# The recurrence's inverse in two steps a level and seven steps a round, with the state's chain first in each step

## The edit

A level now takes two steps. In the first, X is the product with the whole matrix (the level's blocks are not cut out beforehand) and, behind it, Tt is transposed into a bank of its own; VectorE masks X to the level's blocks together with the diagonal, and ScalarE copies the transposition. In the second step one product gives the new Tt, which ScalarE copies; there is no subtraction, since the matrix is kept negative with a diagonal of ones. GpSimd adds that diagonal once a tile and masks no level. `first` and `second` take seven steps instead of eleven and ten, with two products sharing a bank pair in the first step and in the last. In each step the chain's part comes first, then `second`, then `first`. The gate's product and the turning of y move into a fifth program, `late`, one round behind `norm`, and there are twelve rounds. D, two of the products and a part of y move to the upper halves of banks 4 and 5, y and QS get buffers of their own.

```diff
@@ -176,9 +176,9 @@
     masks = []
     for l in range(6):
         m = 1 << l
-        masks.append((t // (2 * m) == s_ // (2 * m)) & ((t // m) % 2 == 1) & ((s_ // m) % 2 == 0))
-    masks += [t > s_, s_ > t, s_ >= t]
-    c["masks"] = np.concatenate([x.astype(f) for x in masks] + [-masks[-1].astype(f), (t == s_).astype(f)], 1)
+        masks.append((t // (2 * m) == s_ // (2 * m)) & ((s_ // m) % 2 == 1) & ((t // m) % 2 == 0) | (t == s_))
+    masks += [s_ > t, s_ >= t, t == s_]
+    c["masks"] = np.concatenate([x.astype(f) for x in masks] + [-(t > s_).astype(f), -(s_ >= t).astype(f)], 1)
...
 
-def chunks(first, second, chain, norm):
+def chunks(first, second, chain, norm, late):
+
 
     at = lambda f, t: f(t) if 0 <= t < 8 else iter(())
-    for t in range(11):
-        together(at(first, t), at(second, t - 1), at(chain, t - 2), at(norm, t - 3))
+    for t in range(12):
+        together(at(chain, t - 2), at(second, t - 1), at(first, t), at(norm, t - 3), at(late, t - 4))
...
-            def inverse(t, l):
+            def level_x(t, l):
 
                 z = t % 2
-                b = 2 * z
-                wait_pair(b, [pr_pool["lv", t, l]])
-                crossed(b, lambda c, q, j: (Ll[z][l % 2][lo(c), lo(2 * j + q)], Tt[z][lo(c), lo(2 * j + q)])).then_inc(*pr_pe("X", t, l))
-                emptied(b, pr_act["X", t, l])
-                yield
-                wait_pair(b)
-                crossed(b, lambda q, c, j: (T_[z][lo(q), lo(2 * j + c)], Xb[z][lo(q), lo(4 * c + j)])).then_inc(*pr_pe("N", t, l))
-                emptied(b, pr_dve["N", t, l])
-                yield
-                if l < 5:
-                    turn(t, l)
-                    yield
-
-            def turn(t, l):
+                wait_pair(2 * z)
+                crossed(2 * z, lambda c, q, j: (L_[z][lo(c), lo(2 * j + q)], Tt[z][lo(c), lo(2 * j + q)])).then_inc(*pr_pe("X", t, l))
+                emptied(2 * z, pr_dve["Y", t, l])
+                wait_all(pe, free[7])
+                for j in range(4):
+                    m = pe.tr(Bk[7][:, 128 * j:128 * j + 128], Tt[z][:, 128 * j:128 * j + 128], ident)
+                m.then_inc(*pr_pe("turn", t, l - 1))
+                free[7] = [pr_act["turn", t, l - 1]]
+
+            def level_t(t, l):
+
                 z = t % 2
-                b = 2 * z
-                wait_pair(b)
-                for j in range(4):
-                    m = pe.tr(Bk[b][:, 128 * j:128 * j + 128], Tt[z][:, 128 * j:128 * j + 128], ident)
-                m.then_inc(*pr_pe("T", t, l))
-                emptied(b, pr_act["T", t, l])
+                wait_pair(2 * z, [pr_act["turn", t, l - 1]])
+                crossed(2 * z, lambda q, c, j: (T_[z][lo(q), lo(2 * j + c)], Yb[z][lo(q), lo(4 * c + j)])).then_inc(*pr_pe("T", t, l))
+                emptied(2 * z, pr_act["T", t, l])
 
             def first(t):
                 z = t % 2
                 b = 2 * z
                 wait_pair(b, [el_dve["rho", 3], el_dve["kht", 3], el_dve["kap", 3], el_dve["bet", 3]])
-                products(b, t, KAP, BET).then_inc(*pr_pe("l", t))
-                emptied(b, pr_dve["l", t])
-                yield
-                wait_pair(b)
-                products(b, t, KHT, KAP).then_inc(*pr_pe("x", t))
+                products(b, t, KAP, BET)
+                products(b, t, KHT, KAP, 1).then_inc(*pr_pe("lx", t))
                 emptied(b, pr_dve["x", t])
                 yield
                 wait_pair(b, [load["vt", t // 2]])
                 straight(b, lambda c, q, j: (Xb[z][lo(c), lo(4 * q + j)], VT[lo(c), t, lo(2 * j + q)])).then_inc(*pr_pe("xv", t))
                 emptied(b, pr_act["xv", t])
                 yield
-                wait_pair(b, [pr_pool["lv", t, 0], load["masks"]])
-                straight(b, lambda c, q, j: (Ll[z][0][lo(c), lo(2 * j + q)], ident64[lo(c), :])).then_inc(*pr_pe("N", t, 0))
-                emptied(b, pr_dve["N", t, 0])
-                yield
-                turn(t, 0)
+                wait_pair(b, [pr_pool["L", t], load["masks"]])
+                straight(b, lambda c, q, j: (L_[z][lo(c), lo(2 * j + q)], ident64[lo(c), :])).then_inc(*pr_pe("N", t))
+                emptied(b, pr_dve["N", t])
                 yield
                 for l in (1, 2):
-                    yield from inverse(t, l)
-
-            def side(t, key):
-
...
+                    level_x(t, l)
+                    yield
+                    level_t(t, l)
+                    yield
+
+            def rows(t, n):
+
...
+            def received(t, key):
+
+                wait_pair(4)
+                products(4, t, BET if key == "ab" else KHT, RHO, 1).then_inc(*pr_pe(key, t))
+                emptied(4, pr_dve[key, t])
 
             def second(t):
                 z = t % 2
                 b = 2 * z
-                beside = {0: "tok", 2: "tok2", 3: "ab", 5: "ak"}
-                n = 0
-                for l in (3, 4, 5):
-                    for _ in inverse(t, l):
-                        if n in beside:
-                            side(t, beside[n])
-                        n += 1
-                        yield
+                level_x(t, 3)
+                rows(t, 0)
+                yield
+                level_t(t, 3)
+                rows(t, 1)
+                yield
+                level_x(t, 4)
+                rows(t, 2)
+                received(t, "ab")
+                yield
+                level_t(t, 4)
+                yield
+                level_x(t, 5)
+                yield
+                level_t(t, 5)
+                received(t, "ak")
+                yield
                 wait_pair(b, [pr_act["tok", t, 0]])
                 crossed(b, lambda c, q, j: (KTk[lo(c), lo(2 * j + q)], Tt[z][lo(c), lo(2 * j + q)])).then_inc(*pr_pe("P", t))
-                emptied(b, pr_act["P", t])
-                yield
-                wait_pair(b)
-                straight(b, lambda c, q, j: (Tt[z][lo(c), lo(2 * j + q)], Xv[z][lo(c), lo(4 * q + j)])).then_inc(*pr_pe("Q", t))
+                straight(b, lambda c, q, j: (Tt[z][lo(c), lo(2 * j + q)], Xv[z][lo(c), lo(4 * q + j)]), 1,
+                         [pr_pe["P", t]]).then_inc(*pr_pe("PQ", t))
                 emptied(b, pr_act["Q", t])
                 yield
 
...
@@ -1426,19 +1422,18 @@
                     m.then_inc(*ch_pe("U", n))
                     emptied(4, ch_dve["U", n])
                     yield
-                    yield
-                    wait_all(pe, free[4] + [pr_act["tok", t, 1], pr_act["tok", t, 2]])
+                    wait_pair(4, [pr_act["tok", t, 1], pr_act["tok", t, 2]])
                     for j in range(4):
                         for q in range(2):
-                            pe.mm(Bk[4][lo(q), lo(j)], NB[z][lo(c), lo(2 * j + q)], U_[z][lo(c), lo(4 * q + j)], True, False)
+                            pe.mm(Bk[4][lo(q), lo(4 + j)], NB[z][lo(c), lo(2 * j + q)], U_[z][lo(c), lo(4 * q + j)], True, False)
                         for q in range(2):
-                            m = pe.mm(Bk[4][lo(q), lo(j)], KH[z][lo(c), lo(2 * j + q)], VT[lo(c), t, lo(2 * j + q)], False, True)
+                            m = pe.mm(Bk[4][lo(q), lo(4 + j)], KH[z][lo(c), lo(2 * j + q)], VT[lo(c), t, lo(2 * j + q)], False, True)
                     m.then_inc(*ch_pe("D", n))
-                    free[4] = [ch_dve["D", n]]
+                    emptied(4, ch_dve["D", n])
                     yield
                     yield
 
-                wait_pair(6, [pr_dve["ab", t], pr_dve["ak", t]])
+                wait_all(pe, free[6] + [pr_dve["ab", t], pr_dve["ak", t]] + free[5])
                 for j in range(4):
                     for k in range(2):
                         for c in range(2):
...
                 free[6] = [ch_out["y", t]]
-                free[7] = [ch_dve["y", t]]
+                free[5] = [ch_dve["y", t]]
                 yield
 
             def norm(t):
-                for _ in range(6):
-                    yield
+                yield from (None,) * 7
+
+            def late(t):
+                yield from (None,) * 3
                 wait_all(pe, free[6] + [load["gate_up"], xg_done["xg"]])
                 pe.mm(Bk[6], XG[0:96, 128 * t:128 * t + 128], UPS[0:96, :], True, True).then_inc(*mm_done("gate_up", t))
                 free[6] = [gn_dve["out", t]]
                 yield
-                pe_turn(pe, ("mr", t), Y3, 4, [gn_dve["out", t]], Banks([7]), lambda j0: tr_act["mr", t, j0])
-
-            chunks(first, second, chain, norm)
+                yield
+                pe_turn(pe, ("mr", t), Y3, 4, [gn_dve["out", t]], Banks([6]), lambda j0: tr_act["mr", t, j0])
+                yield
+                yield
+
+            chunks(first, second, chain, norm, late)
 
...
@@ -2287,50 +2285,43 @@
 
         def dve_chunks(dve):
 
-            def masked(key, t, dst, b, mask, waits):
-                wait_all(dve, [pr_pe[key, t]] + waits)
```

(69 more changed lines are left out.)

## The program it belongs to

```python
def _rwkv7_scan(r, w, k, v, kk, b):
    # (B,S,H,N) float32; state (B,H,N_v,N_k)
    def step(state, inp):
        r_t, w_t, k_t, v_t, kk_t, b_t = inp
        sa = jnp.einsum('bhij,bhj->bhi', state, kk_t)
        state = (state * w_t[:, :, None, :]
                 - sa[..., None] * b_t[:, :, None, :]
                 + v_t[..., None] * k_t[:, :, None, :])
        y = jnp.einsum('bhij,bhj->bhi', state, r_t)
        return state, y
...
mean = jnp.mean(y, axis=-1, keepdims=True)
var = jnp.mean(jnp.square(y - mean), axis=-1, keepdims=True)
yn = ((y - mean) * lax.rsqrt(var + GN_EPS)).reshape(B, S, D_RWKV)
yn = yn * gn_w.astype(f32) + gn_b.astype(f32)
bonus = jnp.sum(rh * kh * r_k.astype(f32), axis=-1, keepdims=True) * vh
out = (yn + bonus.reshape(B, S, D_RWKV)) * g
```

## Where the time went without the edit

| | us |
|---|---|
| median of three runs | 2633.89 |
| profiled execution | 2630.39 |
| its span | 2628.4 |
| TensorE busy in the span | 2449.9 (93%) |
| VectorE, ScalarE, GpSimd busy | 1045.3, 805.8, 331.3 |
| first product of the recurrence starts at | 1527.90 |

### Profiler output for the unedited kernel

One profiled execution on the slowest core, in us unless ns is written; L12 is line 12 of the kernel. 1 busy time (PEld: TensorE's weight loads), 2 busy tenths in 40 slices (PEclk: granted clock), 3 DMA queues, 4 the chain that ended last, 5 costly groups with the idle time before them and its releaser, 6 DMA issues.

```text
span 2628.4 us, 40186 instructions
## 1 busy us (share of the span) xinstructions
PE 2449.9 (93%) x17336; PEld 1936.2 (74%) x17336; DVE 1045.3 (40%) x1819; ACT 805.8 (31%) x1477; POOL 331.3 (13%) x347
## 2 busy tenths in 40 slices
PE   7899989999999998999899988877989999999997
PEld 6776768987565477876688867766778888888885
DVE  6225551221242226106525525553743434343436
ACT  4124442322332215216534433322522222212121
POOL 1200011120101200000000033430310000001013
PEclk9999999999999999999989988987999999999998
DMA  4111111222003333100111210003221111111103
GB/s 156 32 52 39 38 49 64 69 85 102 0 1 101 113 111 115 49 1 1 27 57 33 63 53 4 4 35 136 97 73 49 49 49 48 49 48 49 48 25 128
DMA packets 108736, 151.10 MB, mean 57 GB/s; under 512 B 13680, under 2 KB 70128, under 8 KB 108304
## 3 DMA queue, kind: packets, MB, share of 16 engines
q1 hardware_dynamic: 101120, 121.27, 14.4%
q0 software_dynamic: 7440, 27.27, 2.7%
HBM read 121.25 MB, written 27.26 MB: 57 GB/s over the span
## 4 chain that ended last, share of the span: by engine, by line
PE 83%; DVE 7%; ACT 4%; issue 3%; DMA 1%; POOL 1%; SPq 0%; DVEq 0%; ACTq 0%; POOLq 0%
PE PS L101 78%; PE PS L104 5%; DVE R L71 1%; DVE A L63 1%; DVE RAWS L63 1%; DVE Wr L63 1%; ACT Wr L97 1%; POOL A L63 1%; ACT W L97 1%; DVE W L63 1%; DVE Ar L63 1%; ACT C L97 0%; DMA RAWS<-w_in 0%; ACT A L97 0%; DVE C L68 0%
## 5 line engine op out<-in xcount | busy, mean ns | idle before, releaser
L101 PE MATMUL PS<-Wr,Ar 128*128 128x512 f32 (+2 forms) x3072 | 717.1, 391 | 12.6 <-DVE Ar L63 5.7
L101 PEld LDWEIGHTS PS<-Wr,Ar 128*128 128x128 f32 x3072 | 568.5, 191 | 132.4 <-ACT C L97 9.5
L101 PE MATMUL PS<-Ar,Wr 128*128 128x512 f32 (+1 forms) x2592 | 608.3, 396 | 3.6 <-DVE Ar L63 3.6
L101 PEld LDWEIGHTS PS<-Ar,Wr 128*128 128x128 f32 (+1 forms) x2592 | 492.9, 191 | 109.5 <-DVE Ar L63 4.0
L101 PE MATMUL PS<-Wr,Rr 128*128 128x512 f32 x1536 | 350.6, 389 | 0.0
L63 DVE TENSOR_TENSOR Wr<-RAWS,Wr 128x1024 fp32r<-128x1024 f32 (+2 forms) x150 | 179.4, 1204 | 415.7 <-ACT Wr L97 414.1
L101 PEld LDWEIGHTS PS<-Wr,Rr 128*128 128x128 f32 x1536 | 288.4, 188 | 59.8
L97 ACT ACTIVATE Wr<-RAWS 128x1024 fp32r<-128x1024 f32 (+2 forms) x150 | 154.3, 1039 | 411.7 <-PE PS L101 349.9
L63 DVE TENSOR_TENSOR R<-PS,R 128x512 f32<-128x512 f32 x256 | 171.1, 687 | 129.7 <-PE PS L101 129.7
L97 ACT ACTIVATE R<-PS 128x512 f32<-128x512 f32 (+3 forms) x128 | 70.1, 556 | 414.1 <-PE PS L101 229.8
L101 PE MATMUL PS<-A 64*64 64x64 f32 (+2 forms) x4192 | 157.9, 241 | 26.3 <-DVE A L63 15.5
(11 more groups left out here) (123 smaller groups left out, 2002.1 us busy)
## 6 DMA issues: line engine op xcount, KB each, us to landing
RAWS<-w_in SPq DMA_DIRECT2D x36, 512.0 KB, 4.4
RAWS<-w_ffn_up SPq DMA_DIRECT2D x32, 512.0 KB, 4.1
RAWS<-w_ffn_down SPq DMA_DIRECT2D x32, 512.0 KB, 3.5
RAWS<-w_in_first SPq DMA_DIRECT2D x25, 512.0 KB, 4.3
weights_kept<-C POOLq DMA_DIRECT2D x32, 256.0 KB, 2.3
RAWS<-w_out SPq DMA_DIRECT2D x16, 512.0 KB, 5.3
C<-weights_kept SPq DMA_DIRECT2D x32, 256.0 KB, 2.6
x_kept<-R POOLq DMA_DIRECT2D x16, 512.0 KB, 2.9
```

Of the source, the lines that this page charges most:

```text
L101: return self.e.matmul(out, l, r, start=start, stop=stop) if self.e else self.none
```

## Forecast, written ahead of the run

TensorE was taken to hold the recurrence, with waits and half clock beside its work. Gains of 20, 13, 4 and 2 us, against 1 to 3 us for an added round, made 37 us: 2597 us, range 2580 to 2614.

## Measured

New time over old: 0.9868, so faster.

The changed kernel took 2599.78 us (median of four runs, 2596.04 to 2605.27) against 2634.46 us for the kernel before beside it: a ratio of 0.9868 with a 95% interval of 0.985 to 0.9886, 34.7 us less, clear of the interval. Executions of one kernel spread over some 3 to 11 us, and a trace shows one of them.

The account below looks back on a forecast made before the run.

Parts of the forecast that it names:

- the sum: Over the whole recurrence: gains of 20, 13, 4 and 2 us, against 1 to 3 us for a twelfth round, together 37 us.
- A full round of 29 us: TensorE in the recurrence before the change: some 29 us a full round, from waits and half clock, not only work.
- The work at full clock, 22.5 to 23.5 us: TensorE's matmuls, transposes and gate product in a round: unchanged, 23.5 us at full clock, nearer 22.5 where neighbours overlap.
- What goes are the waits between a level's dependent steps: TensorE in the levels: waits between dependent steps, each an idle 0.7 us when alone, go; seven steps instead of eleven.
- the 4 us of the sum: First round, alone at half clock: loses four dependent steps but keeps the products, a gain of 4 us.
- Two rounds without the chain or the normalization, from 27 to 20.5 us, 13 us: Two rounds in which chain and normalization do not run: each falls from about 27 to 20.5 us, a gain of 13 us.
- Five full rounds from 29 to 25 us, 20 us: The five rounds with all programs: each falls from 29 to 25 us, a gain of 20 us.
- The waits left for ScalarE's copies at the end of a round, 2 to 3 us: Last step of a round: three copies stand in line on ScalarE, leaving 2 to 3 us of waits a round.
- The rival, gaps that hold the clock at half through the rounds: TensorE gaps from state waits and shared banks hold half clock through half the rounds: four of 40 us, 2680 us; slower 0.05.

## Review

### Why the time came as predicted, and the sum did not

The main cause, about half of the 34.7 us gained: in the kernel before, the normalization of an older tile stood on VectorE ahead of a mask that TensorE needed at once. VectorE worked a reduction, a mean and a subtraction (2.25 us) between the state's addition and the mask of x, although that mask's product had ended at 1627.34 us, 2.4 us before the mask began; TensorE idled 2.71 us near the head of each of the five full rounds, and behind it the granted clock fell to 0.50, the lower level of 1.2 GHz, in three of them. With only the normalization moved in the kernel before, and y kept one step ahead of its transposition, the time fell by 18.1 us (2613.03 against 2631.16 us; the interval of the ratio spans some 12 to 20 us). That edit also gave VectorE's wait for ScalarE's root a step of its own, so the two together are what is shown. The other half belongs to the rest of the change. One piece of it was tested: with the turning of y put back into the step of its multiplication, the changed kernel lost 6 to 9 us. What the levels' two steps, the banks and GpSimd's fewer masks are worth one by one is not shown. The opposite test, VectorE's part of the normalization put back to its old steps in the changed kernel, took 2611.64 us, 11.9 us more, but does not price the same thing: there VectorE waited up to 3.12 us for the root, which ScalarE still worked a step later, and the masks stood ahead of the sums all the same.

Point by point, as the prediction had it:

- A full round of 29 us, made of waits and half clock beside the work: right, 29.45 us, and 24.3 us after.
- The work at full clock, 22.5 to 23.5 us: right. The third round, with no normalization in it, took 23.44 us before and 23.49 us after. Between 1590 and 1710 us TensorE was busy 111.39 of 120 us after the change, all at full clock, which is 22.6 us of a round of 24.3.
- What goes are the waits between a level's dependent steps: only in part. In the first round, where one tile is alone, it is shown: 23.46 to 19.74 us, nearly the 4 us of the sum. A wait of 4.25 us for v's transfer stands there now in the place of two for VectorE's masks (3.17 and 0.81 us). In the full rounds, the waits that went were in the greater part not the levels' own: some 18 of the 25.7 us gained were the normalization and the clock that fell behind it. The kernel before's own rounds price the clock: the three with a stretch at half took 29.63, 31.31 and 29.92 us, the two without it 28.13 and 28.27, which is 6.3 us in all. From 28.2 to 25.9 us a round (the latter with the normalization moved and y kept a step ahead in the kernel before), 11.5 us in five rounds, is what the moved normalization gives at full clock; from there to 24.3 us, some 8 us are left for the levels' two steps, the banks, GpSimd's masks and the step of room that y got. The last of these was worth 6 to 9 us when it was taken out of the changed kernel, and 1.8 us are work that only moved to later rounds; so little is left for the levels' steps in these rounds. The rest were not separated further.
- Two rounds without the chain or the normalization, from 27 to 20.5 us, 13 us: the step that failed. They took 19.36 and 23.44 us before, 19.65 and 23.49 after. The 27 us had been carried over from the full rounds and rested on no row; with two or three programs the waits were already covered: between 1560 and 1590 us TensorE was busy 9.3 to 9.4 of every 10 us in the kernel before, and had little to lose. Had fewer steps in the levels saved time wherever programs run together, these rounds would have shown it.
- Five full rounds from 29 to 25 us, 20 us: 25.7 us. The two errors, 13 us too much and 6 us too little, nearly cancel with the 2 us gained in the last rounds and 2.4 us ahead of the recurrence, where nothing had changed and where other profiles of these kernels differ by as much (first products at 1527.4 to 1530.1 us). The time was right by sum, and not by its terms.
- The waits left for ScalarE's copies at the end of a round, 2 to 3 us: smaller, 5.9 us in all between 1590 and 1712 us, some 1.2 us a round, none above 0.74 us.
- The rival, gaps that hold the clock at half through the rounds: it did not come. The granted clock was 1.00 from 1550 to 1730 us.
- That the chain comes first in each step was not priced, rightly: with the old order the changed kernel took 2597.05 us, the same.

The Trainium skill ("TensorE: Matmul & The Clock Gate", section "Architectural detail: the array is 16× 32×32, not 1× 128×128") says that VectorE's queue is worked strictly in order; the mask of x that starts 2.4 us after its product ended, behind three operations of another tile, agrees. The same page's section "HAM oscillation — how this bites in real kernels" puts the loss at half of the throttled time. By that, some 23.6 us at half clock in the five full rounds (stretches of 10 us with 0.66, 0.50 and 0.66 granted hold 6.8, 10 and 6.8 us at 0.50) would have cost 11.8 us; the rounds with and without it differ by 6.3 us in all, and the measurement decides. The rows show where the rest went: in the 10 us behind the wait of 2.71 us TensorE was busy 8.2 us in the two rounds at full clock and 9.9 to 10.0 us in the three with half clock, so a part of the slower work lay where TensorE would else have waited.

### What to carry to other kernels

When several programs are interleaved step by step on in-order engines, first ask of each engine what stands ahead of the evictions that the bounding engine needs next; work of an old tile that nobody waits for belongs behind them, in a step of its own. A wait in such a queue holds all that stands behind it (a reciprocal that waited 3.12 us for a root cost TensorE 3.17 us), so the two ends of a wait are moved together. And a result needs a step of room before its reader. Price each kind of round from its own rows: rounds with fewer programs may already be at their work, and fewer dependent steps then give nothing (here two such rounds took 42.80 us before and 43.14 after). A sum that comes out right can hold two wrong terms, so compare stretch by stretch before believing its reason.

### What the runs showed of the hardware

The mean of `norm`, a VectorE operation on 128x8 numbers in SBUF, took 0.91 us at 1628.23 in the kernel before and 0.17 us in the one after. In the kernel before it ended at 1629.14, when GpSimd's three masks ended (1625.39 + 3.72 = 1629.11). The Trainium skill ("SBUF — State Buffer", section "SBUF: two separate sides") says that VectorE in a two-port mode and GpSimd lock a shared port pair for a whole instruction and that the other blocks; the end of the mean 0.03 us behind that of the masks agrees, though no row shows the mode in which it ran. The reduction ahead of it (0.67 us) ran beside the same masks and took no longer than in the kernel after. All five full rounds show the same 0.90 to 0.91 us, and with the normalization moved in the kernel before the mean took 0.17 us, with the masks still on GpSimd. So GpSimd's level masks, off TensorE's path by themselves, lay on it through VectorE's queue, for 0.74 us of the 2.71 us by this reading; no run took them away alone.

The same idle time of 2.71 us at the same place left the clock at full in two of the five rounds and not in the other three.
